# Encoder layer: modulation weights partly as plain transfers, and the first 32 tiles of the input projection in another order

### Which function is being tuned?

```python
mod = jax.nn.silu(c) @ ada_w + ada_b              # 12 pieces of 512 columns
sh1, sc1, g1, sh2, sc2, g2 = jnp.split(mod, 6, axis=-1)
h = modulate(rmsnorm(x, norm1_g), sh1, sc1)       # h * (1 + sc1) + sh1
proj = h @ w_in                                   # 5 pieces of 512 columns
xr, gr, q, k, v = jnp.split(proj, splits, axis=-1)
y_rnn = rg_lru_group(xr, gr, ...)                 # causal conv of 4 taps, two gates, a scan, times gelu(gr)
y_att = chunk_attention_group(q, k, v, rel_bias)
x = x + g1 * (jnp.concatenate([y_rnn, y_att], -1) @ w_out)
...                                               # norm, ConvFFN, final norm
```

### What does the change do?

Piece 2 of the modulation weights and the first half (4 of 8 row groups) of piece 3 are loaded as float32 by plain transfers that SyncE issues, into two buffers (`adaf`) that lie where h will be; ACT and DVE copy them to bfloat16 in `wring`. All of x is queued at once behind them, without the wait for the modulation pieces. The first 32 tiles go xr and gr of token blocks 0 and 1, then xr and gr of blocks 2 and 3; the second piece of w_in is loaded earlier, once block 1 of x and the four modulation pieces are in. Squares, norm and scaling of blocks 1 to 3 are placed at other tiles on all engines.

```diff
@@ -25,10 +25,12 @@
 
 
 VA0 = 70
+TILES = [(p, t, mc) for p, t in ((0, 0), (0, 1), (1, 0), (1, 1), (0, 2), (0, 3), (1, 2), (1, 3)) for mc in range(4)]
+TILES += [(p, t, mc) for p in range(2, 5) for t in range(4) for mc in range(4)]
 IP_OUT = {}
 _n = {"ip_act": 0, "ip_dve": 0}
 for _i in range(80):
-    _s = "ip_act" if 16 <= _i < 32 or (32 <= _i < VA0 and (_i - 32) % 5 in (0, 4)) else "ip_dve"
+    _s = "ip_act" if TILES[_i][0] == 1 or (32 <= _i < VA0 and (_i - 32) % 5 in (0, 4)) else "ip_dve"
     _n[_s] += 1
     IP_OUT[_i] = (_s, _n[_s])
 
@@ -110,7 +112,7 @@
 
 
 SEMS = (["c_in", "prm0", "prm", "init", "wab", "wxb", "idn", "tn"] + ["x%d" % i for i in range(8)] + ["w%d" % i for i in range(5)]
-        + ["pre_act", "pre_dve", "n1_sqa", "n1_sqd", "n1_mm", "n1_ln", "n1_rstd", "n1_xn", "n1_ha", "n1_hd"]
+        + ["pre_act", "pre_dve", "n1_sqa", "n1_sqd", "n1_mm", "n1_ln", "n1_rstd", "n1_xn", "n1_ha", "n1_hd", "af0", "af1", "af2", "ada_ca", "ada_cd"]
         + ["mod_mm", "mod_dve", "gm1", "gm2", "etab"]
         + ["ip_mm", "ip_act", "ip_dve", "pad", "vones", "rg_conv", "rg_tap", "rg_mm", "rg_act", "rg_dve", "rg_y"]
         + ["at_s", "at_p", "at_m", "at_o", "at_ln", "at_r", "at_yc", "at_y", "op_mm", "op_dve", "op_sq"]
@@ -260,6 +262,8 @@
     sq1 = [alloc("sq1_%d" % i, [128, 512], BF16, at=PB + 6144 + 1024 * i) for i in range(8)]
     rstd1 = [alloc("rstd1_%d" % i, [128, 512], F32, at=TMP + 12288 + 2048 * i) for i in range(2)]
     wring = [alloc("wring%d" % i, [128, 8, 512], BF16, at=a) for i, a in enumerate((WR, WR + 8192, WR + 16384, AR, AR + 8192))]
+
+    adaf = [alloc("adaf%d" % i, [128, 8, 512], F32, at=HY + 16384 * i) for i in range(2)]
     pbuf = [alloc("pbuf%d" % i, [128, 2, 512], BF16, at=PB + 2048 * i) for i in range(4)]
     lr = [alloc("lr%d" % i, [128, 512], F32, at=PB + 8192 + 2048 * i) for i in range(2)]
     yt = [alloc("yt%d" % i, [128, 512], F32, at=TMP + 22016 + 2048 * i) for i in range(2)]
@@ -324,14 +328,15 @@
                 h.dma_start(out=xn[t][:, 4 * k:4 * k + 4, :], in_=x_v[:, 4 * k:4 * k + 4, cols(t)]).then_inc(sem["x%d" % (2 * t + k)], 16)
 
         load_xn(0)
-        load_xn(1)
+
+        for n in range(3):
+            i, k = n // 2, n % 2
+            h.dma_start(out=adaf[i][:, 4 * k:4 * k + 4, :], in_=ada_v[:, 4 * k:4 * k + 4, (2 + i) * 512:(3 + i) * 512]).then_inc(sem["af%d" % n], 16)
+        for t in range(1, 4):
+            load_xn(t)
         for dst, src in ((p_cw, cw), (p_cb, cb), (p_ba, rba), (p_bx, rbx), (p_lam, rlam),
                          (p_n2g, n2g), (p_nfg, nfg), (p_fcw, fcw), (p_fcb, fcb), (p_far, tfar)):
             h.dma_start(out=dst, in_=src[:, :]).then_inc(sem["prm"], 16)
-
-        e.wait_ge("w3", 16)
-        load_xn(2)
-        load_xn(3)
         e.wait_ge("n1_ha", 8)
         e.wait_ge("n1_hd", 8)
         h.dma_start(out=tn[:], in_=tnear.rearrange("p (h n) -> p h n", n=256)).then_inc(sem["tn"], 16)
@@ -394,12 +399,15 @@
         def weights(slot, src, i):
             h.dma_start(out=wring[slot][:], in_=src[:, :, i * 512:(i + 1) * 512]).then_inc(sem["w%d" % slot], 16)
 
-        for i in range(4):
+        for i in range(2):
             weights(i, ada_v, i)
+        h.dma_start(out=wring[3][:, 4:8, :], in_=ada_v[:, 4:8, 1536:2048]).then_inc(sem["w3"], 16)
         weights(4, win_v, 0)
+        e.wait_ge("x3", 16)
+        e.wait_ge("mod_mm", 4)
+        weights(0, win_v, 1)
         e.wait_ge("x7", 16)
-        e.wait_ge("mod_mm", 4)
-        for i in range(4):
+        for i in range(1, 4):
             weights(i, win_v, i + 1)
         h.dma_start(out=wabd[:], in_=wa_bd[:, :]).then_inc(sem["wab"], 16)
         h.dma_start(out=wxbd[:], in_=wx_bd[:, :]).then_inc(sem["wxb"], 16)
@@ -407,7 +415,7 @@
 
         def late_ada(i):
             if i == 4:
-                e.wait_ge("ip_mm", 16)
+                e.wait_ge("ip_mm", 24)
             elif i == 5:
                 e.wait_ge("ip_mm", 32)
             else:
@@ -417,7 +425,7 @@
         def rg_product(u):
 
             j, c0 = u % 4, u // 4 * 1024
-            e.wait_ge(*IP_OUT[16 + 4 * (2 * (u // 4) + 1) + j])
+            e.wait_ge(*IP_OUT[12 + 16 * (u // 4) + j])
             e.wait_ge("rg_dve", 4 * u + 3)
             h.tensor_tensor(gg[:, j, c0:c0 + 1024], gg[:, j, c0:c0 + 1024], t_C[u % 2][:], ALU.mult).then_inc(sem["rg_y"], 1)
 
@@ -518,7 +526,11 @@
         def mod_piece(i):
 
             slot = i if i < 4 else 4 if i % 2 == 0 else 0
-            e.wait_ge("w%d" % slot, 16 if i < 4 else 16 * (i // 2) if slot == 4 else 16 * (i // 2 + 1))
+            if i in (2, 3):
+                e.wait_ge("ada_ca", i - 1)
+                e.wait_ge(*(("ada_cd", 1) if i == 2 else ("w3", 16)))
+            else:
+                e.wait_ge("w%d" % slot, 16 if i < 2 else 16 * (i // 2) if slot == 4 else 16 * (i // 2 + 1))
             e.wait_ge("pre_dve", 2)
             e.wait_ge("mod_dve", i)
             for jj in range(4):
@@ -526,10 +538,10 @@
                     mm = h.matmul(bank(MODB, 1, i * 4 + jj), wring[slot][:, kc, jj * 128:(jj + 1) * 128], c_bf[:, kc:kc + 1], start=kc == 0, stop=kc == 7)
             mm.then_inc(sem["mod_mm"], 1)
 
-        WIN_AT = ((4, 16), (0, 32), (1, 32), (2, 32), (3, 32))
+        WIN_AT = ((4, 16), (0, 32), (1, 32), (2, 16), (3, 32))
 
         def ip_part(i, ka, kb):
-            p, t, mc = i // 16, i % 16 // 4, i % 4
+            p, t, mc = TILES[i]
             slot, count = WIN_AT[p]
             w = wring[slot]
             if ka == 0:
@@ -571,16 +583,12 @@
 
         e.wait_ge("init", 1)
         stats1(0)
-        mod_piece(0)
-        stats1(1)
-        for i in range(1, 4):
+        for i in range(4):
             mod_piece(i)
         for i in range(VA0):
             ip_part(i, 0, 8)
-            if i == 1:
-                stats1(2)
-            elif i == 4:
-                stats1(3)
+            if i in (2, 8, 12):
+                stats1({2: 1, 8: 2, 12: 3}[i])
             if i in GATE_AT:
                 gates(GATE_AT[i])
             if i in MOD_AT:
@@ -629,7 +637,7 @@
             t, m = o // 8, o % 8
             if ka == 0:
                 slot = 1 + m // 4
-                e.wait_ge("w%d" % slot, 48)
+                e.wait_ge("w%d" % slot, 48 if slot == 1 else 32)
                 e.wait_ge("rg_y", 8)
                 e.wait_ge(*OPREV[o])
             for kc in range(ka, kb):
@@ -766,16 +774,16 @@
             e.wait_ge("n1_ln", t + 1)
             h.activation(rstd1[t % 2][:], rstd1[t % 2][:], AF.Exp, scale=-0.5).then_inc(sem["n1_rstd"], 1)
 
-        def h1(t):
+        def h1(t, k0, k1):
             e.wait_ge("gm1", 1)
-            for kc in range(4 if t < 2 else 8):
+            for kc in range(k0, k1):
                 e.wait_ge("n1_xn", 8 * t + kc + 1)
                 h.activation(hy[:, kc, cols(t)], xn[t][:, kc, :], AF.Identity, bias=sh1[:, kc:kc + 1], scale=p_gm1[:, kc:kc + 1]).then_inc(sem["n1_ha"], 1)
 
         def ip_tile(i):
             if IP_OUT[i][0] != "ip_act":
                 return
-            p, t, mc = i // 16, i % 16 // 4, i % 4
+            p, t, mc = TILES[i]
             b = bank(ip_bank(i))
             e.wait_ge("ip_mm", i + 1)
             if p == 1:
@@ -795,7 +803,7 @@
             if u < 4:
                 e.wait_ge(*IP_OUT[4 + j])
             else:
-                e.wait_ge(*IP_OUT[12 + j])
+                e.wait_ge(*IP_OUT[20 + j])
             if u >= 2:
                 e.wait_ge("rg_tap", 3 * (u - 2) + 3)
             h.activation(t_acc[u % 2][:], xrp[:, j, 8 + c0:8 + c0 + 1024], AF.Identity, bias=p_cb[:, j:j + 1],
@@ -803,6 +811,8 @@
 
         def gate_tanh(u):
             j = u % 4
+            if u == 0:
+                e.wait_ge("pre_dve", 6)
             if u == 1:
                 e.wait_ge("rg_tap", 24)
             if u >= 2:
@@ -827,21 +837,33 @@
 
         squares1(0)
         norm1(0)
+        for i in range(2):
+            e.wait_ge("af%d" % (2 * i), 16)
+            h.activation(wring[2 + i][:, 0:4, :], adaf[i][:, 0:4, :], AF.Copy).then_inc(sem["ada_ca"], 1)
+        h1(0, 0, 4)
         squares1(1)
         norm1(1)
+        h1(1, 0, 4)
+        squares1(2)
+        norm1(2)
+        ip_tile(8)
+        h1(2, 0, 4)
+        ip_tile(9)
+        h1(2, 4, 8)
+        squares1(3)
+        ip_tile(10)
+        ip_tile(11)
+        norm1(3)
         e.wait_ge("prm", 16 * 10)
         h.activation(p_cl, p_lam, AF.Exp, scale=-1.0).then_inc(sem["pre_act"], 1)
         e.wait_ge("pre_act", 2)
         h.activation(p_cl, p_cl, AF.Ln, bias=1.0).then_inc(sem["pre_act"], 1)
-        h1(0)
-        h1(1)
-        squares1(2)
-        norm1(2)
-        squares1(3)
-        h1(2)
-        norm1(3)
-        h1(3)
-        e.wait_ge("pre_dve", 6)
+        ip_tile(12)
+        h1(3, 0, 4)
+        ip_tile(13)
+        h1(3, 4, 8)
+        ip_tile(14)
+        ip_tile(15)
         e.wait_ge("pad", 4)
         conv(0)
         for i in range(16, VA0):
@@ -1043,30 +1065,33 @@
         norm1(0)
```

(27 more changed lines are left out.)

### What does the profiler show before the change?

How to read it: one execution, slowest core, us unless ns; L and a number is a source line. 1 busy time by engine, 2 the same in 40 slices (tenths; PEclk the granted TensorE clock), 3 DMA queues, 4 the chain that set the end, 5 groups by cost and what they waited for, 6 DMA issues and landing times.

```text
span 864.7 us, 11909 instructions; the slowest of 8 cores (860.5 to 864.7 us)
## 1 busy us (share of the span) xinstructions
PE 781.3 (90%) x4099; PEld 352.1 (41%) x4099; DVE 521.4 (60%) x617; ACT 426.2 (49%) x518; POOL 254.3 (29%) x193
## 2 busy tenths in 40 slices
PE   0338999997999999889999999999999999999993
PEld 0123445443444444334444444444444444444441
DVE  1537698666544487858777777777777721115233
ACT  1236459888677777457544545454554511112111
POOL 2002004332214454423445353544535250000001
PEclk9999999999999999989999999999999999999997
DMA  9998909976551103399533333444333099004632
GB/s 184 188 246 165 160 7 144 127 119 146 50 190 55 49 2 108 138 171 260 50 38 36 37 37 38 41 41 41 37 38 37 1 109 189 1 1 132 161 97 97
DMA packets 112185, 81.42 MB, mean 94 GB/s; under 512 B 71680, under 2 KB 91520, under 8 KB 112000
## 3 DMA queue, kind: packets, MB, share of 16 engines
q0 software_dynamic: 88608, 37.52, 37.6%
q1 hardware_dynamic: 23520, 43.15, 16.0%
HBM read 101.40 MB, written 16.78 MB: 137 GB/s over the span
## 4 chain that ended last, share of the span: by engine, by line
PE 72%; DMA 7%; ACT 7%; issue 5%; DVE 5%; POOL 2%; another core or an unknown queue 1%; DVEq 0%; ACTq 0%; POOLq 0%
PE psum L707 33%; PE psum L727 15%; PE psum L549 10%; DMA wring<-ada_w 7%; ACT pbuf L885 3%; PE psum L639 3%; PE psum L552 2%; PE psum L625 2%; PE psum L604 2%; PE psum L607 1%; DVE xn L990 1%; PE psum L661 1%; ACT h L901 1%; POOL wd L457 1%
## 5 line engine op out<-in xcount | busy, mean ns | idle before, releaser
L707 PE MATMUL psum<-h,uring 128*128 128x512 bf16 x1408 | 304.9, 379 | 2.5 <-ACT h L901 1.6
L707 PEld LDWEIGHTS psum<-h,uring 128*128 128x128 bf16 x1408 | 137.4, 98 | 169.7 <-issue 4.7
L727 PE MATMUL psum<-gbuf,wd 128*128 128x512 bf16 x704 | 156.8, 379 | 1.1 <-POOL gbuf L467 0.7
L549 PE MATMUL psum<-hy,wring 128*128 128x512 bf16 x512 | 116.9, 387 | 9.2 <-DMA wring<-w_in 8.0
L467 POOL TENSOR_TENSOR gbuf<-cg,cv 128x1024 bf16<-128x1024 f32 x44 | 103.9, 2363 | 21.0 <-DVE cv L1162 20.4
L727 PEld LDWEIGHTS psum<-gbuf,wd 128*128 128x128 bf16 x704 | 68.7, 98 | 84.6 <-issue 2.0
L934 ACT ACTIVATE cg<-psum,prm 128x1024 f32<-128x1024 f32 x44 | 52.9, 1203 | 92.0 <-PE psum L707 92.0
L885 ACT ACTIVATE pbuf<-psum 128x1024 bf16<-128x1024 f32 (+3 forms) x112 | 77.2, 702 | 38.6 <-PE psum L607 27.4
L1175 DVE SCALAR_TENSOR_TENSOR x2b<-psum,prm,x2b 128x512 f32<-128x512 f32 x32 | 23.7, 750 | 116.7 <-PE psum L727 116.7
L859 ACT ACTIVATE sq<-x2b 128x512 bf16<-128x512 f32 x32 | 20.1, 630 | 134.7 <-DVE x2b L1175 134.6
L454 POOL DMA_DIRECT2D uring<-w_up x44 | 39.7, 904 | 152.5 <-PE psum L707 152.5
(11 more groups left out here) (107 smaller groups left out, 834.2 us busy)
## 6 DMA issues: line engine op xcount, KB each, us to landing
wring<-ada_w POOLq DMA_DIRECT2D x12, 1024.0 KB, 12.8
uring<-w_up POOLq DMA_DIRECT2D x44, 256.0 KB, 4.5
xn<-xT SPq DMA_DIRECT2D x8, 1024.0 KB, 16.3
xb<-xT SPq DMA_DIRECT2D x8, 1024.0 KB, 11.0
x2d<-xb SPq DMA_DIRECT2D x8, 1024.0 KB, 9.8
x2b<-x2d SPq DMA_DIRECT2D x8, 1024.0 KB, 12.2
outT<-x2b SPq DMA_DIRECT2D x32, 256.0 KB, 3.3
wd<-w_down POOLq DMA_DIRECT2D x8, 704.0 KB, 22.4
```

The costliest lines, as they stand in the source:

```text
L549: mm = h.matmul(bank(ip_bank(i)), w[:, kc, mc * 128:(mc + 1) * 128], hy[:, kc, cols(t)], start=kc == 0, stop=kc == 7)
L707: mm = h.matmul(bank(b), uring[n % NU][:, kc, :], h2[:, kc, cols(t)], start=kc == 0, stop=kc == 7)
L727: mm = h.matmul(bank(d % 4), wd[m][:, kc, :], gbuf[kc][:, cols(t)], start=kc == 0, stop=kc == NFC - 1)
```

### What were the times without the change?

| | |
|---|---|
| time, median of 3 runs | 866.53 us |
| profiled execution | 866.77 us |
| its span, slowest core | 864.7 us (all cores 860.5 to 864.7) |
| busy over the span | PE 90%, DVE 60%, ACT 49%, POOL 29% |
| 0 to 50 us | PE busy 10.9 of 50 us, DMA share 0.89 to 1.15, 139 to 252 GB/s |
| 50 to 90 us | PE busy 28.8 of 40 us |
| 100 to 120 us | PE busy 20.0, DVE 17.9, ACT 13.2 of 20 us |
| 120 to 140 us | PE busy 20.0, DVE 17.5, ACT 15.6 of 20 us |
| granted TensorE clock | 0.99 over the span |

### What was expected?

Transfers bound the start, then ACT's queue delays DVE's taps to 142 us where PE can bear 138: some 4 us lost, 1 us back from mod pieces, plus 3 us, so 869.5 us, range 861 to 877.

### What happened to the run time?

Slower: a run takes 1.8% more time than it did.

The kernel after takes 881.16 us (median, 881.04 to 944.29), the kernel before 866.35 us beside it: ratio 1.0176, 95% interval 1.0161 to 1.0191, so 15 us slower. In the run of 944.29 us one die ran at a lower granted clock, and it is left out of the ratio. The slowest core's span is 878.3 us (core 7), where it was 864.7 us (core 2).

The account below looks back on a forecast made before the run.

Parts of the forecast that it names:

- where the front's gain would go: ACT's queue by tile 16: the 10 us won at the front are spent there; PE pays some 4 us at tiles 19 to 38.
- the lengths: ACT work ahead of and including conv(0), 27 us; then DVE's taps, table of biases and xr evictions, in all 42 us.
- the table: On DVE, from the start of the taps to their end: the table of biases, put at 3 us.
- when the stretch starts: ACT is full from tile 8's end, about 71 us, so conv(0) ends and the taps begin at about 99 us.
- tile 8 ends at about 71 us: PE's tile 8, with the second block's squares and norm behind it, ends at about 71 us; from there ACT is full.
- The first tile was put at 48 us: Front of the kernel: plain and converting transfers overlap, so the first tile comes at 48 us and not 58.
- x of block 1 was put at 50 us: Transfers at the front: x of block 1 lands behind three plain halves, at about 50 us.
- the 12 us that the sum is short: Whole kernel: the sum was some 4 us paid by PE less 1 us back, plus 3 us; measured 15 us slower.
- the 2 us to spare: Before the change, taps end at about 136.4 us and PE needs their eviction at tile 38, about 138.7 us.
- the end behind the taps: Modulation pieces that no longer wait for their transfer were to give 1 us back.
- The strongest way to the other side: Transfers mix better: x of block 1 lands near 43 us, ACT's full stretch starts 8 us earlier, kernel about 861 us.

### Why was the prediction right in its direction and wrong in its size?

The prediction was 869.5 us, range 861 to 877, slower at 0.5. The kernel is slower, but by 15 us and not 3, so the time lies above the range.

**The main cause.** TensorE gets to the first tile 5.5 us earlier and then takes 85.5 us to the end of tile 31 where it took 66.3 us, so it ends that stretch 13.7 us later (means over the cores). From the last tap to the end the kernels take 726.8 and 727.3 us, so the loss lies ahead of that. What fills the stretch is work of ACT and DVE that used to lie in the wait for weights, or ahead of the tiles that need it, and now stands in one queue with the evictions. Where that work was placed is the largest part, shown by edits: with the change's transfers and order of tiles kept and only the places mended (sums of blocks 2 and 3 behind earlier tiles, half of their scalings on DVE, the first convolutions ahead), the kernel took 877.0 us against 869.0 us, 8.0 us slower and not 14.8; with the old transfers put back as well, 871.35 us against 869.1 us. On this way down 6.8 us belong to the places, 5.7 us to the transfers and 2.3 us to the new order. The split depends on the way, as the parts are not additive: with the old transfers put back and the places left as they are, the kernel took 879.1 us against 867.7 us, so that way the transfers are worth 3.4 us and the places 9.1 us. And with the change's transfers but the old order of tiles it was 11.0 us slower, with the norms in places that were not tuned: 18 matmuls waited 7.2 us for scalings, as the norms of three blocks follow one another ahead of xr tiles.

**Right: where the front's gain would go.** The prediction said that what is won at the front is spent in ACT's queue ahead of the first convolution, and that DVE's taps then hold TensorE. The trace after shows it: ACT has no gap between 82.4 and 106.6 us, TensorE waits 6.3 us for gelu evictions and 4.8 us for xr evictions behind taps. With the convolution and taps of two units moved ahead 5 to 6 us came back, with half of the scalings of blocks 2 and 3 moved from ACT to DVE 4 to 5. But part of the gain is gone before that: 5.8 us at the first tile (core 7 against core 2) are 2.6 us at the end of tile 9, with 3.8 us of waits for h of block 1 between.

**Right, in part by luck: the lengths.** The stretch on ACT from the norm of block 2 to the end of the first convolution was put at 27 us and took 25.5 us (82.35 to 107.9 us). DVE's work to the last tap was put at 42 us and took 42.4 us (108.0 to 150.4 us on core 7). But the terms named for it, 31 us of taps, 3 us of the table and 8 evictions of 0.69 us, add up to 39.5 us and not 42. The trace has more in that time that the sum does not name, among it 3 evictions of q tiles (2.1 us) and idle time (DVE is busy 40.6 of the 42.4 us), so the 42 came out right without its terms. The Trainium skill, "ScalarE: Activation LUTs", section "What ACT_TABLE_LOAD costs", gives 1283 ns for a load and adds a drain of some 1380 ns. The trace has 1283 ns for the load and does not show the drain: a load at 94.75 us began when the gelu ahead of it ended (94.73 us) and the Ln behind it began at 96.04 us.

**Wrong: when the stretch starts.** The step that failed is "tile 8 ends at about 71 us". It ended at 80.2 us, 9 us late. ACT's full stretch and with it the taps began that much later, and the last tap ended at 150.4 us and not 142: 8.4 us of the 12 us that the sum is short. That such a shift reaches the end undiminished fits the kernel with the old transfers put back alone: its full stretch on ACT began 3.4 us earlier (78.9 against 82.35 us), and it was 11.4 us slower and not 14.8. Three terms were left out or too small:

- The first tile was put at 48 us and started at 52.6 us. Transfers did mix: 237 GB/s between 31 and 52 us on core 7, where it was 145 GB/s between 31 and 50 us on core 2. These rates count bytes as written: half a piece loaded plain counts 1024 KB, and so does a whole piece that is converted to bfloat16, so the higher rate is not as much more weight. The prediction gives no rate for the mix, so which part of its 48 us was too good stays open.
- x of block 1 was put at 50 us and its second half landed at 53.6 us. Its squares, sum, norm and scaling then stand between tile 2 and tile 4: the sum follows tile 2 at 60.6 us, and tile 4 does not run freely until 69.4 us.
- The granted clock falls behind these waits. In the lines below (core 7, 10 us each, clock behind the five busy times) it is 0.92 and 0.74. By steps of 1 us it is 0.50 from 69 to 75 us, that is 1.2 GHz, and 1.00 from 76 us on, 2.4 GHz. The 36 matmuls from 69.4 us took 10.8 us, at 217 ns each, as in the 48 matmuls from 129.0 us, they take 7.8 us, so this is 3.0 us. (The column does not show every slow stretch: the first 24 matmuls, from 52.6 us, took 8.1 us at a granted clock of 1.00. Before, the first 16 took 6.6 us, so that is in both kernels.) What went ahead is TensorE idle but for four single matmuls from 64.1 to 69.4 us (busy 1.5 of 5.3 us). Before, one such stretch had 0.83 (70 to 80 us). By the Trainium skill, "TensorE: Matmul & The Clock Gate", section "What's actually happening", the array falls to 1.2 GHz when it has been idle; the trace agrees, here with a stretch that was mostly and not wholly idle.

```profile
60.00:70.00 10.00, 6.21 (x25) 2.25 (x23) 6.82 (x12) 6.24 (x10) 0.00 (x0) 0.92 1.08 230
70.00:80.00 10.00, 10.00 (x35) 3.99 (x35) 6.28 (x11) 0.00 (x0) 4.24 (x6) 0.74 1.05 197
...
90.00:100.00 10.00, 6.75 (x30) 2.58 (x28) 3.62 (x7) 9.76 (x17) 0.00 (x0) 1.00 1.02 144
```

The second line also shows ACT idle for all of 70 to 80 us (0.00), just ahead of the stretch in which it has no gap (the third: 9.76 of 10 us). The convolution of two units fits into that idle time: moved there, it ran at 76.7 us, after a wait for its parameters.

**Wrong, and smaller: the 2 us to spare.** The prediction let the taps end at 138 us before TensorE pays, though they ended at 136.4 us before, so of any shift 1.6 us were to be free. In no run is that seen: in the means of all nine kernels the last tap ends at 134.9 to 148.6 us, always 11.1 us behind the end of tile 31, and the time from it to the end stays at 726.8 to 728.0 us. Why the two move together even where TensorE has no gap ahead of tile 31, as before the change, was not tested. The last 1 to 2 us of the 12 are not accounted for.

**Right, and small:** the end behind the taps hardly moved (0.5 us), where 1 us was expected back from modulation pieces that no longer wait.

**The strongest way to the other side** was x of block 1 and the second w_in piece near 43 us. x landed 10.6 us later than that, at 53.6 us; the loads that stand ahead of it on the same queue are three plain halves of 1 MB.

### What carries over to other kernels?

Time in which an engine waits for a load is often paying for other work; before the load is sped up, list what runs in that wait (here norm and scaling of block 1, done 1.5 us ahead of the first tile) and see that it still ends in time. When tiles of two kinds are put in turns, their evictions and the next block's preparation share one in-order queue, and an eviction that waits for its tile holds back all behind it: work out when the queue starts from the slowest of its inputs, and put what is ready (here the convolution) into the idle time ahead of it. Moving a sum ahead does nothing for the time if the next entry in the queue waits for something else (here for tile 8, which the moved sum pushed back by 1.7 us).

### What did the runs show that was not expected?

The time from the last tap to the end spreads by up to 8 us over the cores of one and the same run. With the places mended, cores 0, 2 and 6 took 724 us for it and core 1 took 732 us. Core 1 is one of four that wait for a late modulation piece at that point of the program (core 0 has no such wait):

```profile
PE psum L539 <- DMA wring<-ada_w: 2.8, 1, 2.8
```

Its granted clock in 180 to 200 us is 0.83, core 0's is 1.00, though core 0 has 0.91 in the next 20 us, where core 1 has 1.00. The other runs lean the same way, with some overlap: cores with a wait of 1.8 us or more for such a piece took 727 to 732 us, cores with none 724 to 728 us. So a wait of 2 to 3 us goes with 0 to 8 us more on its core; that the wait is the cause was not tested.

With much queued, issuing itself took SyncE long: in the kernel after (core 7) the six issues of x behind the plain pieces took 36.4 us together, and ten small parameter loads behind them were issued from 52.8 us on, where before they went out at 9 to 30 us. In the kernel with the convolution moved ahead ACT waited 7.4 us for the last of them.
